# Early second halves of the next stage's weights, in a kernel of two transformer blocks on one core

**Profiler page.** The page is one execution under the profiler, slowest core; times in us unless marked ns, Lnnn a source line. Parts: engine busy times, 40 slices in busy tenths (PEclk is TensorE's granted clock), DMA queues, the critical chain, the costliest instruction groups (busy, mean ns, idle before and its releaser), DMA issues.

```text
span 2430.6 us, 30227 instructions
## 1 busy us (share of the span) xinstructions
PE 2295.8 (94%) x12186; PEld 1845.4 (76%) x12186; DVE 1104.7 (45%) x1502; ACT 855.5 (35%) x852; POOL 872.0 (36%) x386
## 2 busy tenths in 40 slices
PE   6999999989999999999989999999999899999897
PEld 5888887766657778888767778778888777788786
DVE  6422105656754362220180632655555546777502
ACT  4322213347544342221233632332424234333312
POOL 3434344333312434434443243323323133344343
PEclk9999999999999999999999999999999999999998
DMA  4232224334312323322332122212121223323122
GB/s 134 95 104 86 78 92 104 78 53 73 102 63 74 121 70 104 94 72 93 105 97 77 36 78 87 88 52 71 52 71 52 73 102 103 96 89 102 60 91 74
DMA packets 161880, 203.35 MB, mean 84 GB/s; under 512 B 11948, under 2 KB 116727, under 8 KB 161783
## 3 DMA queue, kind: packets, MB, share of 16 engines
q1 hardware_dynamic: 155008, 197.16, 27.0%
q10 hardware_dynamic: 6775, 4.80, 0.7%
HBM read 191.45 MB, written 10.49 MB: 83 GB/s over the span
## 4 chain that ended last, share of the span: by engine, by line
PE 63%; issue 15%; DVE 13%; ACT 4%; POOL 4%; DMA 0%; SPq 0%; POOLq 0%; DVEq 0%; ACTq 0%
PE PS L167 17%; PE PS L169 16%; PE PS L168 16%; POOL wl L158 4%; DVE h_lo L310 2%; PE PS L194 1%; DVE cv L2123 1%; PE PS L195 1%; PE PS L196 1%; PE PS L1007 1%; PE PS L1959 1%; DVE xT L616 1%; PE PS L1962 1%; PE PS L1103 1%; DVE yr_lo L1690 1%
## 5 line engine op out<-in xcount | busy, mean ns | idle before, releaser
L158 POOL TENSOR_TENSOR wl<-raw,wh 128x2048 fp32r<-128x2048 f32 (+1 forms) x214 | 805.6, 3765 | 1407.4 <-ACT wh L149 1407.4
L167 PE MATMUL PS<-h_hi,wh 128*128 128x512 f32 x1696 | 678.3, 400 | 20.7 <-DVE h_lo L310 10.3
L169 PE MATMUL PS<-h_hi,wl 128*128 128x512 f32 x1696 | 664.6, 392 | 0.0
L168 PE MATMUL PS<-h_lo,wh 128*128 128x512 f32 x1696 | 664.0, 392 | 0.0
L149 ACT ACTIVATE wh<-raw 128x2048 fp32r<-128x2048 f32 (+1 forms) x214 | 339.9, 1589 | 803.8 <-PE PS L169 737.1
L167 PEld LDWEIGHTS PS<-h_hi,wh 128*128 128x128 f32 x1696 | 320.7, 189 | 100.7 <-issue 10.0
L169 PEld LDWEIGHTS PS<-h_hi,wl 128*128 128x128 f32 x1696 | 320.3, 189 | 68.3
L168 PEld LDWEIGHTS PS<-h_lo,wh 128*128 128x128 f32 x1696 | 320.9, 189 | 63.5 <-issue 0.7
L167 PE MATMUL PS<-act_hi,wh 128*128 (+1 forms) x528 | 210.0, 398 | 7.9 <-POOL wl L158 6.6
L616 DVE SCALAR_TENSOR_TENSOR xT<-PS,xT 128x512 f32<-128x512 f32 x40 | 27.4, 686 | 407.5 <-PE PS L169 407.3
L168 PE MATMUL PS<-act_lo,wh 128*128 (+1 forms) x528 | 209.5, 397 | 0.0
(11 more groups left out here) (449 smaller groups left out, 2987.2 us busy)
## 6 DMA issues: line engine op xcount, KB each, us to landing
raw<-in_w_in_dram SPq DMA_DIRECT2D x104, 512.0 KB, 4.8
raw<-in_w_up_dram SPq DMA_DIRECT2D x88, 512.0 KB, 4.8
raw<-in_w_down_dram SPq DMA_DIRECT2D x132, 256.0 KB, 2.8
raw<-in_w_gate_dram SPq DMA_DIRECT2D x44, 512.0 KB, 4.0
raw<-in_w_out_dram SPq DMA_DIRECT2D x16, 256.0 KB, 2.7
raw<-in_w_ret_br_dram SPq DMA_DIRECT2D x8, 512.0 KB, 4.6
gates<-stage SPq DMA_DIRECT2D x16, 256.0 KB, 5.4
raw<-in_w_dn_br_dram SPq DMA_DIRECT2D x8, 512.0 KB, 4.7
```

The costliest lines, as they stand in the source:

```text
L158: nc.gpsimd.tensor_tensor(wl[:, slot, 0:size], raw[:, slot, 0:size], wh[:, slot, 0:size].bitcast(F32), ALU.subtract).then_inc(w_lo, 1)
L167: nc.tensor.matmul(dst, sh, mh, start=start, stop=False)
L168: nc.tensor.matmul(dst, sh, ml, start=False, stop=False)
L169: return nc.tensor.matmul(dst, sl, mh, start=False, stop=stop)
```

**Timings so far.**

- time, median of 3 runs (range): 2432.77 us (2432.16 to 2438.23)
- the profiled execution: its time, its span: 2432.74 us, 2430.6 us
- TensorE busy, granted clock over the span: 2295.8 us (94%), 0.981
- VectorE, ScalarE, GpSimd busy: 1104.7, 855.5, 872.0 us
- TensorE idle until `h_lo` (L310) came, line L167; line L194: 10.3 us in 6 waits; 6.4 us in 3 waits
- TensorE idle until the squares' sum (L353) came, L345; L344: 6.4 us in 3 waits; 5.5 us in 2 waits
- granted clock in 2292 to 2300 us, early in dn2: 0.58

**Reference program.**

```python
x = x + 0.5 * swiglu(rms_norm(x, g_ffn1), w1_gate, w1_up, w1_down)   # up0, dn0
proj = rms_norm(x, g_mix) @ w_in                                     # mid1 ...
x = x + merged @ w_out                                               # wout
x = x + 0.5 * swiglu(rms_norm(x, g_ffn2), w2_gate, w2_up, w2_down)   # up1, dn1
proj = rmsnorm(x, g_mix_2) @ w_in_2                                  # ret ...
x = x + merged @ w_o_2                                               # wo
up = causal_dwconv(rmsnorm(x, g_ffn_2) @ w_up_2) + bias              # up2
a, b = split(up); x = x + (silu(a) * b) @ w_down_2                   # dn2
```

**Patch.** While the first units of dn0, wout, dn1 and wo pass through the first half of the slots, the second halves of the next stage's first two units are fetched, rounded and split into the other halves of the slots, with semaphores of their own. The first two units of mid1, up1, ret and up2 are then fetched, rounded and split in their first half alone (1024 columns). In the last step of up2 the rounding of dn2's third unit stands ahead of `high_part` of that step, between it and the evacuation, where it stood behind it.

```diff
     w_used = sem("w_used")
+    e_in, e_hi, e_lo = [sem("e_in0"), sem("e_in1")], sem("e_hi"), sem("e_lo")
+    NEXT = {"dn0": "mid1", "wout": "up1", "dn1": "ret", "wo": "up2"}
+    EARLY = list(NEXT)
+    EH = slice(1024, 2048)
     dve_step, act_step, pool_step = sem("dve_step"), sem("act_step"), sem("pool_step")
...
         load(sp, u, u % 2, [(dst[:, 0:h], src[:, 0:h]), (dst[:, h:nk], src[:, h:nk])])
+    def panel_parts(w, s, k0, c0):
+        dst = raw[:, s, :].rearrange("p (k c) -> p k c", k=4)
+        src = w[k0 * P:(k0 + 4) * P, c0:c0 + 512].rearrange("(k p) c -> p k c", p=P)
+        return [(dst[:, k:k + 1], src[:, k:k + 1]) for k in range(4)]
+    def up_parts(wg, wu, s):
+        dst = raw[:, s, :].rearrange("p (k c) -> p k c", k=4)
+        parts = []
+        for k in (0, 2):
+            for j, (w, c0) in enumerate((wg, wu)):
+                src = w[s * 512 + k * P:s * 512 + (k + 2) * P, c0:c0 + HALF].rearrange("(k p) c -> p k c", p=P)
+                parts.append((dst[:, k:k + 2, j * HALF:(j + 1) * HALF], src))
+        return parts
+    def early_sp(sp, parts):
+        for s in range(2):
+            for dst, src in parts[s][2:4]:
+                sp.dma_start(dst, src).then_inc(e_in[s], 16)
+    def early_act(act, stage):
+        for s in range(2):
+            act.wait_ge(e_in[s], 32 * (EARLY.index(stage) + 1))
+            act.activation(wh[:, s, EH], raw[:, s, EH], ACT.Copy).then_inc(e_hi, 1)
+    def early_pool(pool, stage):
+        for s in range(2):
+            pool.wait_ge(e_hi, 2 * EARLY.index(stage) + s + 1)
+            pool.tensor_tensor(wl[:, s, EH], raw[:, s, EH], wh[:, s, EH].bitcast(F32), ALU.subtract).then_inc(e_lo, 1)
+    def await_early(pe, stage):
+        pe.wait_ge(e_lo, 2 * EARLY.index(stage) + 2)
...
         sq, rstd = nscr[n][:, 0:2, :], nscr[n][:, 3, :]
-        rounds(act, u, 1)
+        size = 1024 if n else 2048
+        rounds(act, u, 1, size)
         for k in range(KD):
...
             if k == 3:
-                rounds(act, u + 1, 1)
+                rounds(act, u + 1, 1, size)
         for k in range(KD):
...
     def norm_pool(pool, u):
-        los(pool, u, 2)
+        los(pool, u, 2, 1024 if u else 2048)
...
-        step(0)
+        if f == 0:
+            step(0)
+        else:
+            for s in range(2):
+                load(sp, u0 + s, s, up_parts(wg, wu, s)[0:2])
         with sp.Fori(1, STEPS) as i:
...
                 pe.wait_ge(up_ev, b0 + i - 1)
+            if raw_h and f:
+                await_early(pe, ("wout", "wo")[f - 1])
             unit_T(pe, u0 + 2 * i, 0, bank, 0, 4, h_hi, h_lo, True, False, fresh)
...
-        def last():
+        def last(meanwhile=None):
             evac(STEPS - 1, 0)
+            if meanwhile:
+                meanwhile()
             high_part(STEPS - 1, 0)
...
-    def down_sp(sp, stage, w, steps):
+    def down_sp(sp, stage, w, steps, following=None):
         u0 = U[stage]
-        with sp.Fori(0, steps) as i:
+        def step(i):
             for s in range(2):
...
-    def down_act(act, stage, steps, before=None, ahead=False):
+        step(0)
+        if following:
+            sp.wait_ge(w_hi, u0 + 1)
+            early_sp(sp, following)
+        with sp.Fori(1, steps) as i:
+            step(i)
+    def down_act(act, stage, steps, before=None):
         u0 = U[stage]
...
-        if ahead:
-            with act.Fori(1, steps) as i:
-                rnd(i)
-        elif before:
+        if before:
             round_unit(act, u0 + 1, 1, u0 // 2, 1024)
-            before()
-            with act.Fori(1, steps) as i:
-                rnd(i)
+            if stage in NEXT:
+                before()
+                rnd(1)
+            else:
+                before(lambda: round_unit(act, u0 + 2, 0, u0 // 2 + 1, 1024))
+                round_unit(act, u0 + 3, 1, u0 // 2 + 1, 1024)
         else:
-            with act.Fori(0, steps) as i:
-                rnd(i)
+            rnd(1)
+        if stage in NEXT:
+            early_act(act, stage)
+        with act.Fori(2, steps) as i:
+            rnd(i)
     def down_pool(pool, stage, steps):
-        with pool.Fori(0, steps) as i:
+        for i in range(2):
+            for s in range(2):
+                lo_unit(pool, U[stage] + 2 * i + s, s, 1024)
+        if stage in NEXT:
+            early_pool(pool, stage)
+        with pool.Fori(2, steps) as i:
             for s in range(2):
...
                 panel(sp, u1 + 5, A['w_q_idx'][0], 0, 2, 0)
+            if u == u1:
+                for s in range(2):
+                    load(sp, u + s, s, panel_parts(w, s, 4 * s, c0)[0:2])
+                continue
             panel(sp, u, w, 0, 4, c0)
...
     def mid1_pe(pe):
+        await_early(pe, "dn0")
         unit_N(pe, u1, 0, 0, 4, h_hi, h_lo, True, False, (h_ready, 2 * KD))
...
         for j, c0 in enumerate((0, 512, 1024, 1536)):
+            if j == 0:
+                for s in range(2):
+                    load(sp, u2 + s, s, panel_parts(w, s, 4 * s, c0)[0:2])
+                continue
             panel(sp, u2 + 2 * j, w, 0, 4, c0)
...
     def ret_pe(pe):
+        await_early(pe, "dn1")
         unit_N(pe, u2, 0, 0, 4, h_hi, h_lo, True, False, (h_ready, 6 * KD))
         unit_N(pe, u2 + 1, 0, 4, 4, h_hi, h_lo, False, True, (h_ready, 6 * KD))
...
-            down_sp(sp, "dn0", A['w1_down'][0], STEPS)
+            down_sp(sp, "dn0", A['w1_down'][0], STEPS, [panel_parts(A['w_in'][0], s, 4 * s, 0) for s in range(2)])
...
-            down_sp(sp, "wout", A['w_out'][0], KD // 2)
+            down_sp(sp, "wout", A['w_out'][0], KD // 2, [up_parts((A['w2_gate'][0], 0), (A['w2_up'][0], 0), s) for s in range(2)])
...
-            down_act(act, "wout", KD // 2, ahead=True)
+            down_act(act, "wout", KD // 2)
...
```

More of the change, by code:

```diff
@@ L2301, in _ @@
             up_sp(sp, 0, (A['w1_gate'][0], 0), (A['w1_up'][0], 0))
-            down_sp(sp, "dn0", A['w1_down'][0], STEPS)
+            down_sp(sp, "dn0", A['w1_down'][0], STEPS, [panel_parts(A['w_in'][0], s, 4 * s, 0) for s in range(2)])
             mid1_sp(sp)
             merge1_sp(sp)
-            down_sp(sp, "wout", A['w_out'][0], KD // 2)
+            down_sp(sp, "wout", A['w_out'][0], KD // 2, [up_parts((A['w2_gate'][0], 0), (A['w2_up'][0], 0), s) for s in range(2)])
             up_sp(sp, 1, (A['w2_gate'][0], 0), (A['w2_up'][0], 0))
-            down_sp(sp, "dn1", A['w2_down'][0], STEPS)
+            down_sp(sp, "dn1", A['w2_down'][0], STEPS, [panel_parts(A['w_in_2'][0], s, 4 * s, 0) for s in range(2)])
             ret_sp(sp)
@@ L2311, in _ @@
             merge2b_sp(sp)
-            down_sp(sp, "wo", A['w_o_2'][0], KD // 2)
+            down_sp(sp, "wo", A['w_o_2'][0], KD // 2, [up_parts((A['w_up_2'][0], 0), (A['w_up_2'][0], FF), s) for s in range(2)])
             up_sp(sp, 2, (A['w_up_2'][0], 0), (A['w_up_2'][0], FF))
@@ L2356, in _ @@
             merge2b_act(act)
-            down_act(act, "wo", KD // 2, ahead=True)
+            down_act(act, "wo", KD // 2)
             norm_act(act, 4, G_FFNB, U["up2"], False)
```

**Outcome.** The kernel now needs 1.0% less time.

| | before | after |
|---|---|---|
| time, median (range) | 2435.5 us (2432.16 to 2438.57, 4 runs) | 2409.32 us (2407.61 to 2411.16, 4 runs) |
| ratio, 95% interval | | 0.9896 (0.9883 to 0.9908) |
| span of the profiled execution | 2430.6 us | 2405.5 us |
| TensorE busy; idle (span less busy) | 2295.8; 134.8 us | 2290.5; 115.0 us |
| granted clock over the span | 0.981 | 0.983 |

A forecast was written before the change was run, and what follows sets the result against it. The prediction took TensorE to bound the kernel, with its idle stretches at the handovers and early in dn2 to be won: 17 + 5 = 22 us off 2432.8, so 2411 us, range 2403 to 2421 us.

The forecast's parts named there:

- The handovers: Handovers into mid1, up1, ret, up2: halved splits take 4.6 us off VectorE's chain, saving 4.3 of 5.4 us waits each, 17 us.
- The moved rounding: Early in dn2: the 6.6 us wait for a split goes, 2 us stays; gain 4.6 us plus a little clock.
- What is added: Four down stages: two half roundings and splits, about 4.6 us GpSimd time each in gaps; perhaps 0 to 0.5 us cost.
- The sum: Whole kernel: 17 us from handovers plus 5 us from dn2, 22 us off 2432.8 us.

**Why the prediction was right, and where a term was off.**

**The main cause.** The kernel went from 2435.5 to 2409.3 us (ratio 0.9896, 0.9883 to 0.9908). 19.0 of the 25.1 us between the profiled executions lie in the four handovers from a down or output projection to the next stage, and there it is the length of GpSimd's subtraction that counts. Before, a split of 4.6 us stopped VectorE's `h_lo` operations (the low parts of the next stage's input), which then took 3.1 and 5.0 us and not 0.74; the residuals, low parts and squares behind them came late, and TensorE waited. With half the split done beforehand, the `h_lo` take 0.74 us again, but for one that still meets the second split (five in 4.95 us, where five alone take 3.39 us). That this is the cause, and not that the weights were ready early, is shown by a kernel that kept the early halves and gave GpSimd a spare subtraction of the same size beside each short split: 16.5 of the 19.0 us came back, and the kernel took 2430.3 us (ratio to before 0.9982). With a memset in the subtraction's place it took 2414.5 us (0.9929), and the `h_lo` beside a memset took 0.74 us.

The Trainium skill, SBUF — State Buffer, section Who interferes with whom, has this as a rule: a VectorE instruction with two SBUF inputs contends with a GpSimd instruction that reads SBUF, "not with one that only writes it". The runs agree on both halves: 2.41 and 2.76 us for an `h_lo` that met a subtraction, 0.74 us for those beside a memset. The residuals, with one input in PSUM, were not stopped either: five of them took 3.49 us beside a split of 4.61 us before, and 3.49 us beside one of 2.43 us after.

**The handovers (forecast 4 x 4.3 = 17 us).** The forecast took 4.3 of the 5.4 us that TensorE waited at up1 for the low parts and the squares, and as much at mid1, ret and up2. Measured were 6.2, 5.1, 3.6 and 4.1 us at mid1, up1, ret and up2, 19.0 in all. The mechanism held: VectorE's chain lost 5.1 to 5.3 us of busy time at each, where 4.6 us were forecast. But the total is near the forecast partly by luck, as it is made up otherwise. TensorE's idle time fell by 12.4 us and not by 17, 2.9 to 3.5 us at each handover: at up1 its waits went from 5.4 us to 2.4 us. No wait for the low parts is left at any of the four, but one of 2.4 to 2.9 us for the squares is, where the forecast left 1.1 us in all. The other 6.6 us are TensorE's busy time, a term the forecast did not have here. Much of it goes with the granted clock, which rose from 0.87 to 0.95 at mid1 and from 0.92 to 1.00 at up1. At ret (0.94, then 0.91) and up2 (0.93 in both) it did not rise, and these gained least; at up2 the same handover took 20.05 us at a clock of 1.00 in the kernel with the early halves alone, and 21.02 us here. The extra at mid1 is partly the fetch, which the forecast left out: with early fetch but no early rounding and splitting, mid1's handover was 1.6 us shorter than before, and the other three as before. An unchanged mid1 handover, in the kernel where only the rounding in dn2 moved, was 1.0 us shorter in its profiled execution too, so 1.6 us is the most that the fetch gave.

**The moved rounding (forecast 4.6 us and a little clock).** The 5 us that went into the sum were too large. Run alone, it gave a ratio of 0.999 (0.9979 to 1.0002), 2.4 us in the middle, where its stretch in the trace was 3.6 us shorter; in the full change that stretch was 3.9 us shorter. The forecast left 2 us of wait in dn2. The split of the third unit, now beside the last convolution of up2, held that up from 2.7 to 4.9 us in its middle part, so the fourth unit came late and TensorE waited 3.1 us for it. In the full change the waits there were 1.8 us for a split and 1.8 us for an evacuation.

**What is added (forecast 0 to 0.5 us a stage).** The sum took nothing off for it, and it cost nothing that the traces show. After, in dn0, the two early splits run from 283.37 to 288.13 and the fifth unit's from 288.09 to 290.48; TensorE needs it only when the fourth is through, at about 291 us, and no wait for a split shows in the down stages of the four handovers longer than before.

**The sum.** 22 us were forecast and 25.1 found in the spans (25.3 by the ratio). The handovers gave 2.0 us more than the 17 forecast, the rounding with its clock 1.1 us less than the 5, and the stretches between, which hold only the added early work, moved by +2.2, -1.6, -2.4 and -0.4 us, together -2.2 us. These 2.2 us are not shown to be the change's: over the seven kernels profiled here the first three of these stretches took 416.2 to 421.2, 346.9 to 348.8 and 783.1 to 789.7 us.

**What to carry to other kernels.**

Where GpSimd and VectorE work side by side, look for one operation whose time is several times its usual one and ends just behind another engine's; the cure is to shorten the other engine's operation at that place, not to make its result ready earlier. Idle halves of buffers in a stage with slack are a good place to do such work beforehand; here that cost nothing that the traces show. A handover's gain is not only the waits: TensorE's busy time in it fell too, where the granted clock rose. When one operation is moved out of a wait, look at what runs beside its new place, and at the next unit in the row: half of a gain can be lost there.

**What the runs showed of the hardware that was not expected.**

The granted clock of stretches far from any edit differs between kernels. The stretch from mid1's reciprocal to wout's first residual has the same products on TensorE in all seven kernels (the early halves of up1, where a kernel has them, lie in its last part, wout) and took 416.2 to 421.2 us in their profiled executions. A window of 35 us in it, away from any edit (columns: stretch, length; busy time of TensorE, its weight loads, VectorE, ScalarE, GpSimd; granted clock, DMA share, GB/s), shows it, starting 105.0 us behind the reciprocal. First before:

```profile
520.30:555.30 35.00, 28.93 (x111) 16.70 (x112) 19.07 (x35) 25.39 (x35) 9.22 (x9) 1.00 0.36 68
```

and after:

```profile
513.70:548.70 35.00, 29.33 (x102) 17.77 (x103) 15.29 (x26) 22.41 (x33) 9.09 (x5) 0.85 0.36 68
```

TensorE pauses in both (6.1 and 5.7 us idle); it was granted its upper level, 2.4 GHz, all the time in one, and fell to the lower one, 1.2 GHz, for a part of the other, which got through fewer products (102 against 111). The Trainium skill, TensorE: Matmul & The Clock Gate, Part 1, has those two levels and a gate that follows how busy TensorE was. The rows agree in that the clock fell in a window with pauses, but it stayed up in the other, with pauses as long. A change's effect of 2 us can hide in this, as it did with the moved rounding alone; cutting the trace at events, stretch by stretch, and comparing several kernels found it there.
